# Encoder attention: the transposes of the probabilities in the rounded float type

## The chip, the core and the metric

The kernel runs on one core of one Trainium2 chip. The metric is the time of one launch on the device, in microseconds; less is better.

## The reference

A trunk of two layers over one sequence of 1,024 tokens with 1,024 features, all in float32. In each layer an RMS norm is followed by one projection whose columns feed three groups of attention heads (A: eight query heads on two key/value heads, B: four heads with latent compression, C: four differential heads with two softmax maps each), then an output projection, a residual, and a gated MLP with a width-3 convolution. Cut to the part that the change touches:

```python
p = softmax_f32(logits, scale, v.dtype)            # groups A and B, for each block of 128 queries
o = jnp.einsum('bkgqs,bskd->bqkgd', p, v)

p = jax.nn.softmax(logits + bias, axis=-1)         # group C
a = p[:, :, 0] - lam * p[:, :, 1]
o = jnp.einsum('bhqs,bshe->bqhe', a, v)
```

## The kernel before

**Types.** Matrix products that must be as exact as float32 are made from three products of a rounded type, `F32R` (four bytes, fewer mantissa bits): high × high, low × high and high × low, where "high" is the rounded value and "low" the rounded remainder. A product on plain float32 operands is one call in the code and two instructions on TensorE.

**Stages of a layer.** Projection (lines 1562 to 1671), attention (1748 to 1756), output projection (1777), MLP (1863 to 1879). Attention runs in 32 units for each layer, in the order B (8 units), C (8), A (16): a unit is one head and one half of the queries (512), so four query tiles of 128. Over both layers that is 16 units of B, 16 of C and 32 of A.

**One unit.** For each query tile ("item"; two for each tile in group C, one for each map) TensorE computes the scores against all 1,024 keys into two PSUM banks (L1658), VectorE takes the negated maximum (L1260; in group C L1257, which adds the distance bias too), and ScalarE writes the exponentials to `prob[:, b, m, :]` and their sums to `rsum` (L929). In group C the second map goes to buffers of its own and is mixed into `prob` (L1329 on VectorE, L712 and L714 on GpSimd). Then come eight steps s, one for each 128 keys. In step s:

- TensorE transposes the four 128×128 blocks `prob[:, b, m, s*P:(s+1)*P]`, m = 0 to 3, into one PSUM bank, 4 + s % 2 (L1730). The probabilities are the operand that is loaded as weights, and the identity (128 columns) streams. That is 2,048 transposes in all.
- ScalarE copies the bank to SBUF: in A and B rounded, to `pth` (L991), after which VectorE writes the remainder to `ptl` (L1365); in C as plain float32, to `ptf`.
- Three steps later (`LAG`) TensorE multiplies by the values: in A and B one product with `pth` and one with `ptl` (L1696, L1697), in C one float32 product (L1692).

Once in a unit four more transposes spread the reciprocal sums over the partitions (L1743), with the plain identity.

**Order.** Each engine's order is written out by hand. A unit's eight steps on TensorE are interleaved with the scores of the next unit's items (`STEP_OF`) and the last value products of the unit before; VectorE and ScalarE interleave their maxima and exponentials of the next unit with the remainders and copies of this one in the same way. Scores wait until the exponentials of the item two before have been read out of the banks (`EXP_CREDIT`), a transpose waits until the bank two steps back is free (`transposed_free`), and the first transposes of a unit of C wait for its mixed maps.

**The start.** SP issues the constants (identity included, L469) and the eight tiles of x. TensorE waits for the constants and transposes x as it lands (L1536). ScalarE's first work in the kernel is L824, which writes the first gained tile after VectorE has copied a tile of x.

Of the kernel before, what the change touches and what calls it, by code (L numbers as in the profile page):

```python
# [17 lines left out]
F32R = mybir.dt.float32r  # L18
F16 = mybir.dt.float16
ALU = mybir.AluOpType  # L20
ACT = mybir.ActivationFunctionType
AX = mybir.AxisListType

P = 128
L, T, D = 2, 1024, 1024
# [105 lines left out]
def build(nc, x_in, first_gain, w_in, w_uq, w_ukv, w_out, w_up, w_down, vecs, consts, dist, rope_a, rope_b, out):  # L131
# [11 lines left out]
    ctx = ExitStack()  # L143
    with ctx:
        def sb(stack, name, shape, dt=F32):
            return stack.enter_context(nc.sbuf_tensor(name, shape, dt))


        vec, cst = sb(ctx, "vec", [P, VW]), sb(ctx, "cst", [P, CW])
        gain0 = sb(ctx, "gain0", [P, KT])  # L150
        small = sb(ctx, "small", [P, 10])
        xsum, xroot, xinv = (sb(ctx, n, [P, TT]) for n in ("xsum", "xroot", "xinv"))
        yroot, yinv = sb(ctx, "yroot", [P, TT]), sb(ctx, "yinv", [P, TT])
# [5 lines left out]
        ident, ones, blk = cst[:, C_ID:C_ID + P], cst[:, C_ONE:C_ONE + P], cst[:, C_BLK:C_BLK + P]  # L159
# [40 lines left out]
        vfull0 = sb(ph2, "vfull0", [P, TT, P])  # L200
        prob1b = sb(ph2, "prob1b", [P, 2, T])
        vfull = [vfull0, sb(ph2, "vfull1", [P, TT, P])]
        prob = sb(ph2, "prob", [P, 2, 4, T])
        vst = [sb(ph2, "vst0", [P, TT, P], F32R), vst1]
        nmx = sb(ph2, "nmx", [P, 2, 8])
# [5 lines left out]
        ps = ctx.enter_context(nc.psum_tensor("ps", [P, 8, HALF], F32))  # L211

        def sem(name):
            return ctx.enter_context(nc.semaphore(name))
# [2 lines left out]
        settled = {n: sem("settled_" + n) for n in ("PE", "DVE", "Activation", "Pool", "SP")}  # L217
        const_loaded, vec_loaded = sem("const_loaded"), sem("vec_loaded")
        dve_step = sem("dve_step")

        xt_done, xt_copied, x_root, x_inverted = sem("xt_done"), sem("xt_copied"), sem("x_root"), sem("x_inverted")
        x_in_full = [sem(f"x_in_full{m}") for m in range(TT)]
# [138 lines left out]
        def first_banks(t):  # L361

            return ps[:, 2 * (t % 4):2 * (t % 4) + 2, :]

        def two(ap):

            return ap.rearrange("p (b n) -> p b n", b=2)
# [46 lines left out]
        def own_items(y):  # L414

            return y["items"] - ahead(y) if y else 0
# [375 lines left out]
        def _(act):  # L792
# [12 lines left out]
            def hi_item(l, n, wait=True):  # L805
                it, w = ITEMS[n], wslot(wraw, n % 2)
                act.wait_ge(wraw_full[n % 2], (l * RAWS[n % 2] + raw_dmas(n)) * 16)
                if it == "uq":
                    act.activation(wqh[:, 0, :], w[:, 0:384], ACT.Copy)
                    act.activation(wqh[:, 1, :], w[:, 384:768], ACT.Copy).then_inc(w_hi, 1)  # L810
                elif it == "ukv":
                    act.activation(wkh[:, :], w[:, 0:512], ACT.Copy).then_inc(w_hi, 1)
                else:
                    if wait:
                        act.wait_ge(proj_done, l * NT + it - 1)
                    act.activation(wslot(w0h, it % 2), w, ACT.Copy).then_inc(w_hi, 1)

            act.wait_ge(const_loaded, 32)
            for t in range(KT):
                if t < KT // 2:  # L820
                    act.wait_ge(x_final, t + 1)
                else:
                    act.wait_ge(xt_done, t + 1)
                act.activation(two(xgh[:, t, :]), first_banks(t), ACT.Identity, scale=gain0[:, t:t + 1]).then_inc(xg_hi, 1)  # L824
                if t >= KT // 2:
                    act.activation(two(xT[:, t, :]), first_banks(t), ACT.Copy).then_inc(xt_copied, 1)
                if t < 2:
                    hi_item(0, t, wait=False)
# [703 lines left out]
        @block.tensor  # L1532
        def _(pe):
            pe.wait_ge(const_loaded, 32)
            def first_transpose(t, m):
                return pe.transpose(ps[:, 2 * (t % 4) + m // 4, m % 4 * P:(m % 4 + 1) * P], stage[m][:, t * P:(t + 1) * P], ident)  # L1536

            for m in range(TT):
                pe.wait_ge(x_in_full[m], 16)
                for t in range(KT // 2):  # L1540
                    ins = first_transpose(t, m)
                    if m == TT - 1:
                        ins.then_inc(xt_done, 1)
            for t in range(KT // 2, KT):
                pe.wait_ge(x_final, t - 3)
                pe.wait_ge(xg_lo, t - 3)
                for m in range(TT):
                    ins = first_transpose(t, m)
# [10 lines left out]
            for l in range(L):  # L1559
# [80 lines left out]
                def score_item(x, i):  # L1640
                    it, st, b = x["item0"] + i, stack[x["par"]], x["half"]
                    if i == 0 and x["half"] == 0:
                        g = x["group"]
                        pe.wait_ge(stack_full[x["par"]], (l * LOADED[0] + LOADED0[g] + LOADS[g] + x["pair"] * LOADS[g]) * 16)
                    if x["k"] == 0 and i < 2:
                        pe.wait_ge(z_ready, l * NT + NT - 1 + i)
                    pe.wait_ge(exp_done, l * NS + it - 1 + EXP_CREDIT)
                    qt = i // 2 if x["group"] == "C" else i
                    c0 = b * HALF + qt * P
                    if x["group"] == "A":  # L1650
                        rows, terms = P, ((0, 1), (0, 2))
                    elif x["group"] == "B":
                        rows, terms = 96, ((0, 2), (1, 2), (0, 3))
                    else:
                        rows, terms = P, ((2 * (i % 2), 2 * (i % 2) + 1),)
                    for n, (q, k) in enumerate(terms):
                        for kh in range(2):
                            ins = pe.matmul(score_banks(i)[:, kh, :], st[q][0:rows, c0:c0 + P], st[k][0:rows, kh * HALF:(kh + 1) * HALF],  # L1658
                                            start=n == 0, stop=n == len(terms) - 1)
                    ins.then_inc(scores_done, 1)  # L1660
# [12 lines left out]
                def transposed_free(x, prev, s):  # L1673

                    y, n = (x, s - 1) if s >= 2 else (prev, s + 7)
                    if y is None:
                        return
                    if y["group"] == "C":
                        pe.wait_ge(pt_hi, l * (8 * NU) + y["u"] * 8 + n)
                    else:  # L1680
                        pe.wait_ge(pt_lo, l * (8 * NAB) + y["ab"] * 8 + n + PT_CREDIT)
# [32 lines left out]
                def pe_unit(x, prev, nx, after):  # L1714
                    b = x["half"]
                    for s in range(8):
                        if nx and s in STEP_OF[own_items(nx)]:
                            score_item(nx, STEP_OF[own_items(nx)][s])
                        if after and s in EARLY_STEP_OF[after["group"]]:
                            score_item(after, EARLY_STEP_OF[after["group"]][s])  # L1720
                        if s == 0:
                            if x["group"] == "C":
                                pe.wait_ge(mixed_first, l * (2 * NC * NPM) + NPM * (x["u"] - U_C + 1))
                                pe.wait_ge(mixed, l * (2 * NC * NDM) + NDM * (x["u"] - U_C + 1))
                            else:
                                pe.wait_ge(exp_done, l * NS + x["item0"] + 4 + EXP_CREDIT)

                        transposed_free(x, prev, s)
                        for m in range(4):
                            ins = pe.transpose(ps[:, 4 + s % 2, m * P:(m + 1) * P], prob[:, b, m, s * P:(s + 1) * P], ident)  # L1730
                        ins.then_inc(trans_done, 1)
                        if s >= LAG:
                            value_product(x, s - LAG)
                        elif prev:
                            value_product(prev, 8 + s - LAG)
                        if s == 6:
                            pe.wait_ge(dinv_done, l * NU + x["u"] + 1)
                            if prev and prev["group"] == "C":
                                pe.wait_ge(o_ready, l * NU + prev["u"] + 1 + O_CREDIT)
                            elif prev:  # L1740
                                pe.wait_ge(o_read, l * NAB + prev["ab"] + 1 + O_CREDIT)
                            for m in range(4):
                                ins = pe.transpose(ps[:, 7 - b, m * P:(m + 1) * P], dinv[:, m:m + 1].to_broadcast([P, P]), ident)  # L1743
                            ins.then_inc(norm_done, 1)
                        if x["k"] == NU - 1 and s in (2, 3):
                            sum_squares_c(s - 2)
# [220 lines left out]
```

## Time and profile before

| | |
|---|---|
| Median of 3 runs | 2973.75 us (2973.37 to 2975.53) |
| Profiled execution, own time | 2976.88 us |
| Its span, first to last instruction | 2975.0 us |
| Attention, both layers | 244 to 680 us and 1706 to 2145 us |
| Lengths of steady units | A 11.34 us, B 13.22 us, C 17.36 us |
| TensorE busy over the span | 97% |
| Mean granted TensorE clock | 0.997 of full |

A unit's length is the distance between the first transposes of two units in a row. "PE" is TensorE's products and transposes, "PEld" its weight loads, which overlap them; DVE is VectorE, ACT ScalarE, POOL GpSimd, SP the queue that issues transfers. The busy time of PE contains the depth of its pipeline, so a group's mean duration is longer than what it takes out of the stream; the distance between starts is what it takes. The chain of waits gives that distance.

### The profile page before, as it was taken

How to read it: one execution, taken by the hardware profiler on the slowest of the kernel's cores; microseconds unless marked ns; L12 is line 12 of the kernel's file. 1: busy time of each engine (PE TensorE's matmuls, PEld its weight loads, DVE VectorE, ACT ScalarE, POOL GpSimd, SP SyncE). 2: the span in 40 equal slices, each digit the busy share in tenths (PEclk: the TensorE clock that was granted, in tenths of full speed). 3: DMA queues.
4: the chain of work that ended last, by engine and by line, in shares of the span. 5: the costliest groups of instructions: out<-in, count | busy, mean ns of one | idle time of the engine just before them, and what ended most of it. 6: DMA issues, size and time to landing. Idle time of an engine off the chain costs nothing.

```text
span 2975.0 us, 36854 instructions
## 1 busy us (share of the span) xinstructions
PE 2885.8 (97%) x13552; PEld 2308.7 (78%) x13552; DVE 1996.5 (67%) x2316; ACT 1319.3 (44%) x1843; POOL 462.1 (16%) x243
## 2 busy tenths in 40 slices
PE   7999889999999999999999998899999999999998
PEld 5777656888888888888877785578888888888887
DVE  3987887992465555556678878889716565565555
ACT  4326888993322212221333387889824222212223
POOL 1211332223300000000131123322341000000002
PEclk9999999999999999999999999999999999999999
DMA  5455333432112111111135643234312111112102
GB/s 198 152 170 127 79 82 67 88 78 97 43 60 68 43 42 57 42 42 42 41 133 195 171 98 72 64 86 95 110 43 71 43 56 43 42 42 59 54 29 57
DMA packets 236532, 236.67 MB, mean 80 GB/s; under 512 B 59520, under 2 KB 199680, under 8 KB 236416
## 3 DMA queue, kind: packets, MB, share of 16 engines
q1 hardware_dynamic: 236416, 235.13, 27.9%
q8 instruction: 72, 1.18, 0.2%
q14 instruction: 44, 0.36, 0.0%
HBM read 184.24 MB, written 50.86 MB: 79 GB/s over the span
## 4 chain that ended last, share of the span: by engine, by line
PE 82%; DVE 10%; issue 4%; ACT 3%; DMA 1%; SPq 0%; POOL 0%; ACTq 0%; DVEq 0%
PE ps L1819 31%; PE ps L1834 16%; PE ps L1556 11%; PE ps L1658 8%; PE ps L1730 6%; PE ps L1696 3%; PE ps L1697 3%; DVE ps L1257 2%; PE ps L1692 2%; PE ps L1799 1%; DVE r L1242 1%; PE ps L1743 1%; DVE prob L1329 1%; PE ps L1587 1%; DVE r L1285 0%
## 5 line engine op out<-in xcount | busy, mean ns | idle before, releaser
L1658 PE MATMUL ps<-stack 128*128 128x512 f32 (+1 forms) x1152 | 344.6, 416 | 44.7 <-ACT prob L929 19.1
L1455 DVE TENSOR_TENSOR xT<-ps,xT 128x512 f32<-128x512 f32 x352 | 241.4, 690 | 210.3 <-PE ps L1834 210.0
L1658 PEld LDWEIGHTS ps<-stack 128*128 128x128 f32 (+1 forms) x1152 | 204.8, 189 | 155.7 <-ACT prob L929 51.7
L1730 PEld LDWEIGHTS ps<-cst,prob 128*128 128x128 f32 x2048 | 254.1, 142 | 88.9 <-issue 19.5
L1730 PE MATMUL ps<-cst,prob 128*128 128x128 f32 x2048 | 310.1, 274 | 7.7 <-issue 4.0
L929 ACT ACTIVATE prob<-ps,nmx 128x1024 f32<-128x1024 f32 x256 | 284.6, 1112 | 22.8 <-PE ps L1730 12.3
L1365 DVE TENSOR_TENSOR ptl<-ps,pth 128x512 fp32r<-128x512 f32 x384 | 259.1, 685 | 48.9 <-ACT pth L991 42.1
L1420 DVE SCALAR_TENSOR_TENSOR cv<-u,vec,cv 128x1024 f32<-128x1024 f32 x176 | 225.8, 1283 | 89.0 <-ACT cv L1070 78.7
L1082 ACT ACTIVATE ah<-cv 128x1024 fp32r<-128x1024 f32 x44 | 46.7, 1061 | 528.9 <-DVE cv L1433 528.9
L1819 PE MATMUL ps<-xgh,w0h 128*128 128x512 f32 x704 | 274.9, 390 | 0.0
L1819 PE MATMUL ps<-xgl,w0h 128*128 128x512 f32 x704 | 274.0, 389 | 0.0
L1819 PE MATMUL ps<-xgh,w0l 128*128 128x512 f32 x704 | 274.0, 389 | 0.0
L1260 DVE TENSOR_REDUCE nmx<-ps 128x1 f32<-128x1024 f32 x192 | 233.8, 1218 | 57.7 <-PE ps L1658 56.2
L1070 ACT ACTIVATE cv<-u,vec 128x1024 f32<-128x1024 f32 x88 | 109.6, 1246 | 349.4 <-DVE u L1414 348.6
L991 ACT ACTIVATE pth<-ps 128x512 fp32r<-128x512 f32 x384 | 228.9, 596 | 67.9 <-PE ps L1730 58.9
L1834 PE MATMUL ps<-ah,dnh 128*128 128x512 f32 x640 | 249.2, 389 | 0.0
L1834 PE MATMUL ps<-al,dnh 128*128 128x512 f32 x640 | 249.1, 389 | 0.0
L1834 PE MATMUL ps<-ah,dnl 128*128 128x512 f32 x640 | 249.1, 389 | 0.0
L1819 PE MATMUL ps<-xgl,w1h 128*128 128x512 f32 x640 | 249.1, 389 | 0.0
L1819 PE MATMUL ps<-xgh,w1h 128*128 128x512 f32 x640 | 249.1, 389 | 0.0
L1819 PE MATMUL ps<-xgh,w1l 128*128 128x512 f32 x640 | 249.1, 389 | 0.0
L1414 DVE TENSOR_TENSOR u<-ps,rstd 128x512 f32<-128x512 f32 x176 | 118.4, 687 | 189.8 <-PE ps L1819 189.7
(252 smaller groups left out, 5558.1 us busy)
## 6 DMA issues: line engine op xcount, KB each, us to landing
wraw<-in_w_up SPq DMA_DIRECT2D x88, 512.0 KB, 5.0
draw<-in_w_down SPq DMA_DIRECT2D x22, 1024.0 KB, 4.9
stack<-ka_d SPq DMA_DIRECT2D x64, 256.0 KB, 5.6
wraw<-in_w_in SPq DMA_DIRECT2D x30, 512.0 KB, 4.3
vst<-v_d SPq DMA_DIRECT2D x48, 256.0 KB, 3.8
x_d<-xT SPq DMA_DIRECT2D x2, 4096.0 KB, 17.4
wraw<-in_w_out SPq DMA_DIRECT2D x16, 512.0 KB, 5.2
stack<-qc_d SPq DMA_DIRECT2D x64, 128.0 KB, 3.5
```

The lines of the kernel that those rows point to most:

```text
L929: act.activation(two(dst), score_banks(i), ACT.Exp, bias=nmx[:, b, i:i + 1], scale=scale, accum_out=rsum[:, b, i:i + 1]).then_inc(exp_done, 1)
L991: act.activation((ptf if x["group"] == "C" else pth)[:, s % NPT, :], ps[:, 4 + s % 2, :], ACT.Copy).then_inc(pt_hi, 1)
L1260: dve.tensor_reduce(nmx[:, b, i:i + 1], src, AX.XY, ALU.max, negate=True).then_inc(max_done, 1)
L1365: dve.tensor_tensor(ptl[:, s % NPT, :], ps[:, 4 + s % 2, :], pth[:, s % NPT, :].bitcast(F32), ALU.subtract).then_inc(pt_lo, 1)
L1414: ins = dve.tensor_tensor(u[:, c, 1 + b * HALF:1 + (b + 1) * HALF], ps[:, base + 2 * c + b, :], rstd[:, b * HALF:(b + 1) * HALF], ALU.mult)
L1420: return dve.scalar_tensor_tensor(cv[:, c, :], u[:, c, k:k + T], vec[:, bass.ds(f + (V_CONV + 2 * k * FT + c * FT), 1)], cv[:, c, :], ALU. ...
L1455: ins = dve.tensor_tensor(xs, ps[:, 4 + j % 4, :], xs, ALU.add)
L1556: ins = pe.matmul(outs[b], a, x_[:, b * HALF:(b + 1) * HALF], start=start and n == 0, stop=stop and n == 2)
L1658: ins = pe.matmul(score_banks(i)[:, kh, :], st[q][0:rows, c0:c0 + P], st[k][0:rows, kh * HALF:(kh + 1) * HALF], start=n == 0, stop=n == le ...
L1730: ins = pe.transpose(ps[:, 4 + s % 2, m * P:(m + 1) * P], prob[:, b, m, s * P:(s + 1) * P], ident)
L1819: ins = pe.matmul(ps[:, base + 2 * c + b, :], a[:, o:o + P], x_[:, k, b * HALF:(b + 1) * HALF], start=k == 0 and n == 0, stop=k == KT - 1 ...
L1834: ins = pe.matmul(ps[:, 4 + j % 4, :], a[:, f, t * P:(t + 1) * P], x_[:, slot + f, b * HALF:(b + 1) * HALF], start=n == 0, stop=n == 5)
```

## The change

Three things. An identity of the rounded type, `ident_r`, is made by ScalarE from the loaded one, and TensorE waits for it before its first instruction. A tensor `prob_r` of the rounded type is declared over the bytes of `prob`; nothing is written through it. The transposes of the probabilities read `prob_r` and `ident_r` and write the PSUM bank through a view of the rounded type. The other transposes keep the plain type.

```diff
+        ident_r = sb(ctx, "ident_r", [P, P], F32R)
...
+        same = ExitStack()
+        prob_r = sb(same, "prob_r", [P, 2, 4, T], F32R)
+        same.close()
         prob = sb(ph2, "prob", [P, 2, 4, T])
...
+        ident_rounded = sem("ident_rounded")
...
             act.wait_ge(const_loaded, 32)
+            act.activation(ident_r[:, :], ident, ACT.Copy).then_inc(ident_rounded, 1)
             for t in range(KT):
...
             pe.wait_ge(const_loaded, 32)
+            pe.wait_ge(ident_rounded, 1)
             def first_transpose(t, m):
...
                         for m in range(4):
-                            ins = pe.transpose(ps[:, 4 + s % 2, m * P:(m + 1) * P], prob[:, b, m, s * P:(s + 1) * P], ident)
+                            ins = pe.transpose(ps[:, 4 + s % 2, m * P:(m + 1) * P].bitcast(F32R), prob_r[:, b, m, s * P:(s + 1) * P], ident_r[:, :])
                         ins.then_inc(trans_done, 1)
```

## Rows read from the trace of the kernel before

**Rows 1.** Page, parts 1, 4 and 5: engine totals, lines on the chain, groups of two lines.

```profile
PE 2885.8 (97%) x13552; PEld 2308.7 (78%) x13552; DVE 1996.5 (67%) x2316; ACT 1319.3 (44%) x1843; POOL 462.1 (16%) x243
...
PE ps L1819 31%; PE ps L1834 16%; PE ps L1556 11%; PE ps L1658 8%; PE ps L1730 6%; PE ps L1696 3%; PE ps L1697 3%; DVE ps L1257 2%; PE ps L1692 2%; PE ps L1799 1%; DVE r L1242 1%; PE ps L1743 1%; DVE prob L1329 1%; PE ps L1587 1%; DVE r L1285 0%
...
L1730 PEld LDWEIGHTS ps<-cst,prob 128*128 128x128 f32 x2048 | 254.1, 142 | 88.9 <-issue 19.5
L1730 PE MATMUL ps<-cst,prob 128*128 128x128 f32 x2048 | 310.1, 274 | 7.7 <-issue 4.0
...
L1365 DVE TENSOR_TENSOR ptl<-ps,pth 128x512 fp32r<-128x512 f32 x384 | 259.1, 685 | 48.9 <-ACT pth L991 42.1
```

**Rows 2.** The chain of waits through one unit of group A (start us, us, what).

```profile
by line: PE ps L1658 32.7%; PE ps L1730 30.8%; PE ps L1697 18.3%; PE ps L1696 16.3%; PE ps L1743 3.9%
...
555.31 0.44 PE ps L1730 x4
555.75 0.23 PE ps L1696
...
556.21 0.92 PE ps L1658 x4
```

**Rows 3.** The same, one unit of group B.

```profile
by line: PE ps L1658 42.0%; PE ps L1730 26.5%; PE ps L1697 15.7%; PE ps L1696 14.1%; PE ps L1743 3.3%
```

**Rows 4.** The same, one unit of group C.

```profile
by line: issue 42.5%; DVE ps L1257 18.5%; PE ps L1692 9.9%; PE ps L1658 9.6%; DVE prob L1329 7.8%; PE ps L1730 5.0%; DVE rinv L1324 4.9%; DVE nmx L1257 3.2%; DVE osum L1347 1.9%; ACT prob1a L929 1.3%; DVE rinv L1323 0.9%; DVEq L255 0.1%
...
399.74 0.86 PE ps L1692 x2
```

**Rows 5.** Busy time of each engine in these units (B, C, A), with clock and DMA share.

```profile
core 0: us, PE busy (x) PEld busy (x) DVE busy (x) ACT busy (x) POOL busy (x), PEclk, DMA share, GB/s
298.32:311.54 13.22, 13.22 (x78) 11.06 (x76) 10.76 (x15) 10.99 (x20) 2.56 (x2) 1.00 0.42 101
396.18:413.54 17.36, 15.55 (x68) 9.05 (x69) 15.54 (x30) 14.42 (x27) 6.48 (x3) 1.00 0.44 114
555.15:566.49 11.34, 11.34 (x70) 9.50 (x69) 10.44 (x15) 10.78 (x20) 2.58 (x2) 1.00 0.40 85
```

**Rows 6.** Timeline of weight loads: transposes that start late (two, then all four).

```profile
413.51 0.20 PEld L1730 LDWEIGHTS ps<-cst,prob 128*128 128x128 f32 x2 [0.50 <-issue]
...
413.51 0.42 PEld L1730 LDWEIGHTS ps<-cst,prob 128*128 128x128 f32 x4 [0.50 <-issue]
```

**Rows 7.** Timeline of weight loads: two of the rounded type that start late.

```profile
398.57 0.30 PEld L1658 LDWEIGHTS ps<-stack 128*128 128x128 f32 x2 [1.73 <-ACT prob1a L929]
```

**Rows 8.** Timeline of DVE in a unit of group A.

```profile
557.49 1.19 DVE L1260 TENSOR_REDUCE nmx<-ps 128x1 f32<-128x1024 f32 x1
558.60 1.28 DVE L1365 TENSOR_TENSOR ptl<-ps,pth 128x512 fp32r<-128x512 f32 x2
```

**Rows 9.** Timeline of ACT in a unit of group A.

```profile
556.79 1.12 ACT L929 ACTIVATE prob<-ps,nmx 128x1024 f32<-128x1024 f32 x1
...
557.90 1.21 ACT L991 ACTIVATE pth<-ps 128x512 fp32r<-128x512 f32 x2
559.00 1.11 ACT L929 ACTIVATE prob<-ps,nmx 128x1024 f32<-128x1024 f32 x1
```

**Rows 10.** ACT in one unit of group C by line, what ended its idle time.

```profile
L929 ACT ACTIVATE prob<-ps,nmx 128x1024 f32<-128x1024 f32 x4 | 4.5, 1116 | 1.0 <-PE ps L1730 0.8
```

**Rows 11.** Timeline of the start: issue of the constants, PE's first transposes, ACT.

```profile
0.73 0.40 SPq L469 DMA_DIRECT2D cst<-in_consts  x1
...
6.38 1.08 PE L1536 MATMUL ps<-cst,z 128*128 128x128 f32 x4 [6.38 <-DMA z<-in_x]
...
17.46 1.28 ACT L824 ACT_TABLE_LOAD   x1 [17.46 <-DVE xT L1148]
18.76 1.11 ACT L824 ACTIVATE xgh<-ps,gain 128x1024 fp32r<-128x1024 f32 x1
```

**Rows 12.** DMA issues of the first 30 us: the constants, KB each, us to landing.

```profile
cst<-in_consts SPq DMA_DIRECT2D x1, 195.0 KB, 2.3
```

## The prediction

> **What bounds the kernel now.** I read the page first. TensorE is busy 97% of the span and makes most of the chain that ended last; the transposes of the probabilities, L1730, are 6% of that chain, some 178 of 2975 us [rows 1]. So they are neither hidden nor large, and the question is what one costs in the stream. The group's mean of 274 ns doesn't say, since it contains the pipeline's depth [rows 1]. The chain of waits does: four of them take 0.44 us, 0.109 us each, and the 2,048 together 223 us, of which the 178 lie on the path [rows 1, 2].
>
> Next, who sets the pace of each kind of unit. I took the chain through one steady unit of each group. In A it is TensorE alone, L1730 with 30.8% of 11.34 us, 3.49 us, which is all 32 of a unit's transposes [rows 2]. In B it is TensorE alone as well, 26.5% of 13.22 us, 3.50 us [rows 3]. In C it is the round from scores to maximum to exponential and back, with the mixing; L1730 has 5.0% of 17.36 us, 0.87 us, which is 8 transposes of 32 [rows 4]. The table of busy times agrees: PE has no idle time in A and B, and 1.8 us in a unit of C. It shows also what comes next: in B the other engines are busy 10.76 and 10.99 of 13.22 us, but in A DVE is busy 10.44 and ACT 10.78 of 11.34 us [rows 5].
>
> **The transposes themselves.** The instructions stay the same in number; only the type changes. The trace has no transpose of the rounded type, so its cost is bounded from its two parts.
>
> The stream: a product of the rounded type takes 0.23 us for 512 columns [rows 2], so 0.058 us for 128. A product in plain float32 is two instructions of 0.43 us each [rows 4], so 0.108 us for 128 columns in each, and that is just what a transpose takes now. The plain transpose thus streams two cycles for a column (0.107 us is 256 cycles at 2.4 GHz, the level that the clock column's 1.00 stands for), the rounded product one.
>
> The weight load: where transposes start late, two loads take 0.20 us together with one of 0.14 us in them, so they are 0.06 us apart; the next two are held back to 0.11 us each by the stream [rows 6, 1]. Rounded loads for a product that start late span 0.30 us for two of 0.19, 0.11 us apart [rows 7]. So if the new transpose loads as the present transpose does, the loader allows 0.060 us; if it loads as a rounded product does, 0.11 us, and nothing is gained.
>
> Lower bound 0.060 us, upper bound on a gain 0.109 us (no change), and above that a cost if a short rounded stream takes more passes (rival 3). No row decides between the two ends. A transpose has to carry all four bytes of each element through, which the rounded product doesn't, so I don't expect the whole factor of two; I take the middle of 0.058 and 0.109, 0.083 us, which saves 26 ns for each. Both ends are kept for the range.
>
> The Trainium skill, FP8 and Floating Point Precision, section TensorE Precision Notes, says that true FP32 goes through the array in four passes, while reduced-precision FP32 reads the four bytes and shortens them. Two instructions of 0.43 us against one of 0.23 us [rows 4, 2] agree with that for products. By that rule alone a transpose of the rounded type would be at the lower bound, which is rival 1; whether a transpose counts passes as a product does no row shows.
>
> **What it is worth by unit.**
> - B: 32 × 26 ns = 0.83 us. PE goes from 13.22 to 12.39, still over 10.99 of ACT, so all of it shows. 12 of the 16 units are of this steady kind: 10 us. The other four, at the ends, are held by other things as well; with the first two and the last two of A I give these edges 2 us.
> - A: PE alone would go to 10.51 us. ACT's 10.78 us busy leaves 0.56 us, if all of it were needed. It isn't: busy time counts each instruction's tail, and back to back the next work starts 1.11 us after an exponential's start, 0.01 before the exponential of 1.12 us has ended and with the read of its sum still to end [rows 9]. DVE shows it more clearly: a maximum of 1.19 us is followed after 1.11, and two remainders of 0.685 us [rows 1] end 1.28 us after the first began, so they start 0.60 apart [rows 8]. Its need is 4 × 1.11 + 8 × 0.60 + some 0.7 us for one more addition of 512 columns and a small reciprocal = 9.94 us. Both stay under 10.51, but with little room, and the engines wait for each other in a fixed order. I take 0.65 us, between 0.56 and 0.83, for 30 units: 19.5 us.
> - C: 8 × 26 ns = 0.2 us for 16 units, 3.3 us. These are the transposes behind which an exponential waits, which cost ACT 0.8 us of idle time in a unit [rows 10]. The rest of C's transposes are covered by PE's 1.8 us of idle time and the round beside it; without that cover they would give 0.6 us more for each unit, 10 us.
>
> Together 35 us.
>
> **The copy of the identity and the wait at the start.** The copy is one ScalarE instruction over 128 columns, well below the 1.11 us of one over 1,024 columns. The constants are issued at 0.73 us and land 2.3 us later [rows 11, 12]; the gain, issued next, some half a microsecond after that, about 3.6 us. ScalarE loads its table in 1.28 us before its first activation [rows 11], so `ident_r` is there about 3.6 + 1.3 + 0.3 = 5.2 us. TensorE's first transpose waits for x until 6.38 us [rows 11], so the new wait is hidden with 1.2 us to spare; without that cover it would cost what it is late. Behind it on PE is all of the start. On the other side, the table load now sits at 17.46 us, right before the first gained tile on which everything up to the first projection hangs [rows 11]. With the copy ahead of it the table load moves to 3.6 us, into idle time: −1.3 us, if both functions use the same table, 0 if not. I take −1.3. The semaphore and the two declarations cost nothing: they issue no instruction but one wait, covered as said.
>
> **Sum.** 10 + 2 + 19.5 + 3.3 + 1.3 = 36 us. From the profile's own 2976.88 us that gives 2940.8; the profile lies 3.1 us (0.1%) over the median of the runs, so against the median it is 2937.7: 2938 us.
>
> **Rivals.**
> 1. *The rounded transpose streams at the product's rate* and is held only by its loader, 0.060 us: 49 ns saved for each, 1.57 us in a unit. For it: the product's factor of two. Against: the four bytes. B gives 12 × 1.57 = 19 us, C 0.4 × 16 = 6, the edges 3, the start 1.3. In A the bound moves to DVE and ACT: at most 11.34 − 9.94 = 1.40 us, and more likely 1.0, so 30 us (42 at most). That is 60 us, 2914 (at the extreme 2902).
> 2. *No change in the transposes*: the same two cycles a column, or a loader at 0.11 us. For it: rows 7, and that the present transpose takes exactly the time of half a float32 product whose whole content it must move. Then only the table load is left: 2972.5 us. [...]
> 3. *Slower: a short stream of the rounded type takes more passes.* All rounded products in this trace have 512 columns, so none shows what 128 cost. Four passes would be 4 × 0.058 = 0.23 us, near the 2 × 0.109 of a whole float32 product. Taking 0.217, each transpose costs 0.108 more, 3.46 us a unit: 48 units of A and B give some 160 us, and 16 of C, which absorb 1.8 us of it, some 30: about 3165 us. The place is L1730 in every unit; it decides as soon as a transpose takes more than 0.109 us, since PE has no idle time in A and B.
>
> **How the numbers follow.** The middle case has 0.52, rival 1 0.18, rival 2 0.21, rival 3 0.09. A measurement of this kernel tells about 0.2%, 6 us, from no change. The middle case and rival 1 are faster by more than that: 0.70. Rival 2 is the same: 0.21. Rival 3 is slower: 0.09. The forecast is 2938. The range has to reach rival 2 at its upper end, 2974, and takes in most of rival 1 below, 2908; it leaves out rival 3 and the extreme of rival 1, some 0.13. The middle case alone, with A between 0.56 and 0.83 and the transpose between 0.075 and 0.09, is 2925 to 2952.
>
> **What the profile would show.** The chain through a unit of A should read about 0.33 us for four L1730 in place of 0.44, and the unit 10.5 to 10.8 us; B 12.4; C 17.2. The group of L1730 should have a mean near 250 ns. In A idle time on PE should appear, ended by DVE `ptl` or ACT. ACT's table load should be near 3.6 us and L824 at 17.5. It is wrong if the four still take 0.44 us, if they take 0.24 (then A is short and waits), or if they take 0.9; and in its size if A gains less than 0.56 us, because the fixed order of DVE and ACT costs more than their busy time says.

## The result, and the profile after

The changed kernel took 2959.1 us in the median of 4 runs (2955.6 to 2959.99), against 2974.64 us before: a ratio of 0.9943, 95% interval 0.9927 to 0.9959. So it is faster by 15.5 us, and by less than half of the 36 us that the sum said. Five more runs of it (e12) gave 0.9952 (0.9939 to 0.9966). Its profiled execution took 2959.69 us with a span of 2957.8 us, 17.2 us less than the span before, and a mean granted clock of 0.992 against 0.997.

The page of the changed kernel, parts 1, 4 and 5, beside [rows 1]. The transposes are L1737 now, the value products L1703 and L1704, the scores L1665:

```profile
PE 2869.4 (97%) x13552; PEld 2278.2 (77%) x13552; DVE 1990.9 (67%) x2316; ACT 1317.6 (45%) x1844; POOL 463.3 (16%) x243
...
PE ps L1826 31%; PE ps L1841 16%; PE ps L1563 11%; PE ps L1665 9%; PE ps L1737 5%; PE ps L1703 4%; PE ps L1704 3%; PE ps L1699 2%; DVE ps L1263 2%; PE ps L1806 1%; DVE r L1248 1%; PE ps L1750 1%; PE ps L1594 1%; DVE r L1285 0%; DVE r L1291 0%
...
L1737 PEld LDWEIGHTS ps<-ident_r,prob_r 128*128 128x128 f32 x2048 | 231.8, 142 | 100.0 <-issue 23.5
...
L1737 PE MATMUL ps<-ident_r,prob_r 128*128 128x128 f32 x2048 | 246.4, 244 | 10.1 <-issue 5.8
```

L1737 has 5% of the chain where L1730 had 6%. The line of the view by source gives minimum, median and maximum of a duration in ns; the first fence is the changed kernel, the second the kernel before:

```profile
L1737 PEld LDWEIGHTS ps<-ident_r,prob_r x2048: 137/140/370, 241.6 to 2125.3; 128*128 128x128 f32 x187
L1737 PE MATMUL ps<-ident_r,prob_r x2048: 220/246/628, 241.6 to 2125.3; 128*128 128x128 f32 x187
```

```profile
L1730 PE MATMUL ps<-cst,prob x2048: 269/272/456, 244.1 to 2142.0; 128*128 128x128 f32 x187
```

A transpose that nothing holds up has gone from 269 to 220 ns, 49 ns less. If the latency behind the last column is the same in both, this is the stream: 0.107 us has become 0.058, the rate of a rounded product. The profile models where a product or transpose ends, so these durations alone don't prove it; e2 does, below. The median fell by 26 ns only, since most of them wait inside their duration.

The chain of waits through a steady unit of A in the changed kernel, beside [rows 2]:

```profile
by line: PE ps L1665 33.5%; PE ps L1737 23.8%; PE ps L1703 21.8%; PE ps L1704 18.8%; PE ps L1750 4.0%; issue 0.2%
...
547.42 0.30 PE ps L1737 x4
547.71 0.30 PE ps L1703
548.01 0.23 PE ps L1704
548.24 0.93 PE ps L1665 x4
...
555.13 0.02 issue
555.15 0.53 PE ps L1737 x4
555.68 0.30 PE ps L1703
```

And through one of B, beside [rows 3]:

```profile
by line: PE ps L1665 43.8%; PE ps L1703 19.1%; PE ps L1737 18.8%; PE ps L1704 16.6%; PE ps L1750 3.5%
...
1749.84 0.29 PE ps L1737 x4
1750.12 0.30 PE ps L1703
1750.42 0.23 PE ps L1704
```

Four transposes take 0.29 to 0.30 us in place of 0.44, a little better than the 0.33 forecast. But the product behind them, L1703, takes 0.30 us where L1696 took 0.23. A group of four with its first product took 0.67 us and takes 0.60: 0.07 to 0.08 us saved, not 0.15. In A one group in the unit takes 0.53 us. The same units by engine (A, then B; columns as in [rows 5]):

```profile
547.26:558.24 10.98, 10.96 (x69) 8.89 (x68) 10.33 (x15) 10.64 (x20) 2.56 (x2) 1.00 0.39 84
1749.67:1762.21 12.54, 12.54 (x78) 10.46 (x77) 10.57 (x15) 10.91 (x20) 2.57 (x2) 1.00 0.44 104
```

A lasts 10.98 us here and 10.97 in the mean of the steady ones (11.34 before), B 12.62 in layer 1 and 12.53 in layer 2 (13.21 before), C 17.36 (17.36 before). Why B is 0.09 us shorter in layer 2, no run shows.

Stage by stage, from the first transposes of units in both traces, in us (less is minus):

| stretch | before | after | change |
|---|---|---|---|
| start to the first transpose of attention | 244.1 | 241.6 | −2.5 |
| B, both layers | 116.0 + 115.3 | 112.7 + 112.2 | −6.5 |
| C, both layers | 137.1 + 137.1 | 136.6 + 136.6 | −1.0 |
| A, first 15 units of both layers | 170.7 + 170.7 | 165.7 + 165.6 | −10.1 |
| last unit of layer 1, MLP, projection of layer 2 | 1038.0 | 1040.5 | +2.5 |
| last unit of layer 2 to the end | 845.9 | 846.3 | +0.4 |

Two things in it were not in my sum: A gained half of what I gave it, and stretches without any transpose of the probabilities became longer.

### The profile page after: what moved, and what is told of

It is laid out like the page before. It is cut to its first block, busy times and chain, and to the rows that moved or that the text cites. A ratio compares the mean times of both kernels' runs of the same rounds, so it can differ in the third digit from the quotient of the medians.

```text
span 2957.8 us, 36854 instructions
## 1 busy us (share of the span) xinstructions
PE 2869.4 (97%) x13552; PEld 2278.2 (77%) x13552; DVE 1990.9 (67%) x2316; ACT 1317.6 (45%) x1844; POOL 463.3 (16%) x243
## 4 chain that ended last, share of the span: by engine, by line
PE 83%; DVE 9%; issue 4%; ACT 3%; DMA 1%; SPq 0%; POOL 0%; ACTq 0%; DVEq 0%
PE ps L1826 31%; PE ps L1841 16%; PE ps L1563 11%; PE ps L1665 9%; PE ps L1737 5%; PE ps L1703 4%; PE ps L1704 3%; PE ps L1699 2%; DVE ps L1263 2%; PE ps L1806 1%; DVE r L1248 1%; PE ps L1750 1%; PE ps L1594 1%; DVE r L1285 0%; DVE r L1291 0%
## 5 line engine op out<-in xcount | busy, mean ns | idle before, releaser
L1665 PE MATMUL ps<-stack 128*128 128x512 f32 (+1 forms) x1152 | 346.3, 418 | 44.7 <-ACT prob L935 19.0
L1665 PEld LDWEIGHTS ps<-stack 128*128 128x128 f32 (+1 forms) x1152 | 206.9, 191 | 159.2 <-ACT prob L935 51.4
L1737 PEld LDWEIGHTS ps<-ident_r,prob_r 128*128 128x128 f32 x2048 | 231.8, 142 | 100.0 <-issue 23.5
L1737 PE MATMUL ps<-ident_r,prob_r 128*128 128x128 f32 x2048 | 246.4, 244 | 10.1 <-issue 5.8
```

Source lines behind the costliest of these rows:

```text
L1737: ins = pe.transpose(ps[:, 4 + s % 2, m * P:(m + 1) * P].bitcast(F32R), prob_r[:, b, m, s * P:(s + 1) * P], ident_r[:, :])
```

## Experiments

### e1: the start alone

```diff
-ins = pe.transpose(ps[:, 4 + s % 2, m * P:(m + 1) * P].bitcast(F32R), prob_r[:, b, m, s * P:(s + 1) * P], ident_r[:, :])
+ins = pe.transpose(ps[:, 4 + s % 2, m * P:(m + 1) * P], prob[:, b, m, s * P:(s + 1) * P], ident)
```

> Only the copy of the identity and TensorE's wait for it are kept; all transposes are of the plain type. Theory: the table load leaves the path, the first gained tile comes 1.3 us earlier, and the whole is 1 to 2 us (0.05%) faster than before, which is within the noise. The granted clock is as before (0.997). Rival: the start is worth the 2.5 us by which attention began earlier in the changed kernel's trace; then 2.5 us, and the rest of that kernel's gain shrinks to 14.

Measured: 2973.76 us against 2975.97, ratio 0.9994 (0.9985 to 1.0003), 11 and 15 runs. No difference that can be told from none, as the theory said; the medians are 2.2 us apart, so the rival's 2.5 us isn't excluded either. The timeline of ScalarE at the start of the changed kernel shows the mechanism:

```profile
0.73 1.28 ACT L824 ACT_TABLE_LOAD   x1 [0.73 <-PEq L1968]
3.43 0.31 ACT L824 ACTIVATE ident_r<-cst 128x128 fp32r<-128x128 f32 x1 [1.42 <-DMA gain<-in_first_gain]
16.91 1.11 ACT L830 ACTIVATE xgh<-ps,gain 128x1024 fp32r<-128x1024 f32 x1 [13.16 <-DVE xT L1154]
```

The table load sits at 0.73 us, even earlier than I had put it, since it doesn't wait for the constants. The copy ends at 3.74 us, and TensorE's first transpose starts at 6.03, so the new wait is covered. The first gained tile comes at 16.91 in place of 18.76 us [rows 11]: 1.28 us of this is the table load; the rest is x, which landed earlier in this execution (TensorE's first transpose starts at 6.03 in place of 6.38 us). In e1's own trace the table load sits at 0.73 us too, and the first gained tile comes at 17.26 us. The mean clock was 0.9957 over the 11 runs, and 0.9958 over the 15 of the kernel before. The changed kernel differs from e1 in the type of the transposes alone, so the type makes the rest of the gain, and the fall of the clock with it.

### e2: the last transpose of four plain

```diff
 for m in range(4):
-    ins = pe.transpose(... .bitcast(F32R), prob_r[...], ident_r[:, :])
+    if m < 3:
+        ins = pe.transpose(... .bitcast(F32R), prob_r[...], ident_r[:, :])
+    else:
+        ins = pe.transpose(..., prob[...], ident)
```

> Of each four transposes the last (m = 3) is of the plain type. Theory (exposed load): a rounded transpose takes 0.084 us in the stream, but behind the fourth stands the value product's weight load of 0.108 us, which a rounded transpose doesn't cover and a plain one just does; so a group of four with its first load takes 3 x 0.084 + 0.108 = 0.36 us in both kernels, and the steady unit of B stays at 12.5 to 12.6 us and that of A near 11.0. Rival (even saving): each rounded transpose saves 18 ns and the plain one gives its own back, 8 x 0.018 = 0.15 us a unit; B 12.7 to 12.8.

Measured in one run: 2951.12 us. B's steady units fell to 12.44 us, A's to between 10.86 and 11.02. The even saving is out: a plain transpose in the place of a rounded one cost nothing, and it even gained 0.1 us a unit, which neither theory had. The chain through a unit of B (L1738 the three rounded, L1740 the plain one):

```profile
282.81 0.21 PE ps L1738 x3
283.02 0.13 PE ps L1740
283.15 0.23 PE ps L1703
```

The group is 0.34 us, and the product behind it is back at 0.23: 0.57 us, against 0.60 with four rounded and 0.67 with four plain. The weight loads of the next group, from its second transpose on, show where the 0.03 us come from:

```profile
284.85 0.23 PEld L1738 LDWEIGHTS ps<-ident_r,prob_r 128*128 128x128 f32 x2
285.02 0.14 PEld L1740 LDWEIGHTS ps<-cst,prob 128*128 128x128 f32 x1
285.06 0.21 PEld L1703 LDWEIGHTS ps<-pth,vst 128*128 128x128 f32 x1
285.19 0.19 PEld L1704 LDWEIGHTS ps<-ptl,vst 128*128 128x128 f32 x1
```

The two rounded loads are 0.09 us apart, and the plain one starts 0.08 us behind the second. But the product's load starts only 0.04 us after the plain one: a plain load doesn't hold the loader for the 0.085 us of a rounded one. The third rounded transpose is then held by its own stream alone, and the plain one streams for 0.107 us and covers the product's load of 0.108: 2 × 0.085 + 0.058 + 0.108 + 0.23 = 0.57 us. This settles a rival that my theory didn't name, namely that a rounded transpose simply streams in 0.084 us. Then four rounded ones would take the same 0.60 us, but three and a plain one 3 × 0.084 + 0.107 + 0.23 = 0.59, and B would have stayed near 12.6 us instead of 12.44.

### e3 and e4: each group issued twice

```diff
-for m in range(4):
+for m in (0, 1, 2, 3, 0, 1, 2, 3):
```

e3 does it with plain transposes, e4 with rounded ones; the second four repeat the first, over the same bank.

> Each group of four plain transposes is issued twice over the same bank, so that the price of four more stands alone. Both theories: 8 x 4 x 0.109 = 3.49 us more in a unit of B, 13.21 to 16.70; A 11.34 to 14.8; the whole near 3170 us.

> The same with rounded transposes. Exposed load: the four added ones stand ahead of transposes, not ahead of a product, and take 4 x 0.084 us: 8 x 0.336 = 2.69 us more in a unit of B, 12.6 to 15.3. Even saving at 18 ns: 8 x 4 x 0.090 = 2.9 us more, 15.5. At the loader's 0.060 us it would be 1.9 us more, 14.5. The whole near 3090 us. If rounded transposes lower the granted clock by themselves, it is lower here than in e3 and than 0.992.

Measured in one run each: e3 3162.71 us at a clock of 0.995, e4 3087.53 at 0.993. The chain in B, first e3, then e4:

```profile
302.31 0.87 PE ps L1737 x8
303.19 0.23 PE ps L1703
```

```profile
302.96 0.63 PE ps L1737 x8
303.59 0.30 PE ps L1703
```

Eight plain ones take 0.87 us; eight rounded ones 0.63, and the product behind them 0.30 again. B's steady unit is 16.64 and 15.24 us. The 32 added plain transposes thus cost 3.43 us, 0.107 each, and the 32 added rounded ones 15.24 − 12.6 = 2.6 to 2.7 us, 0.082 to 0.085 each. Where rounded transposes follow each other, one saves 24 ns, close to the 26 of the prediction; the first group saves 0.6 to 0.7 us a unit where four times that rate says 0.8. What is missing is the exposed load at the group's end, once for each group and not for each transpose. e4's clock of 0.993 isn't below the changed kernel's 0.990 to 0.994, so the fall of the clock doesn't grow with the number of rounded transposes, as far as one run can tell.

### e5: VectorE relieved

The second product of A and B reads `pth` once more in place of `ptl`, so the low part of the probabilities is left out and the high part counted twice; the remainder is computed for 128 of 512 columns. The output is no longer that of attention, but TensorE has the same number and shapes of instructions.

```diff
-dve.tensor_tensor(ptl[:, s % NPT, :], ps[:, 4 + s % 2, :], pth[:, s % NPT, :].bitcast(F32), ALU.subtract)
+dve.tensor_tensor(ptl[:, s % NPT, 0:P], ps[:, 4 + s % 2, 0:P], pth[:, s % NPT, 0:P].bitcast(F32), ALU.subtract)
...
-pe.matmul(ps[:, 6 + b, :], v[:, s, :], ptl[:, s % NPT, :], start=False, ...)
+pe.matmul(ps[:, 6 + b, :], v[:, s, :], pth[:, s % NPT, :], start=False, ...)
```

> The changed kernel, but VectorE writes the remainder ptl for 128 of 512 columns only, and the second value product of groups A and B reads pth in its place: the low part of the probabilities is left out, TensorE's instructions stay the same in number and shape. Theory (A waits for VectorE): the 0.4 us in each unit of A in which TensorE's transposes wait for ptl goes, and A falls from 10.97 to 10.75 us or a little less, which is 11.34 less eight times the 0.074 us that a group of four saves in B; B stays at 12.5 to 12.6. Rival (A's transposes save less by themselves): A stays at 10.9 to 11.0.

Measured in one run: 2947.86 us at a clock of 0.992. A fell from 10.97 to 10.71 us (every second unit of layer 2 10.79), B stayed at 12.62. This shows the second half of A's loss: with VectorE's remainders cut short, A gives the same 0.6 us a unit as B. The waits of the changed kernel over units of A, 497 to 650 us, then the same of the kernel before over as long a stretch, 503 to 656 us (us in total, times, longest):

```profile
PEld ps L1737 <- DVE ptl L1371: 5.7, 14, 0.4
```

```profile
PEld ps L1730 <- DVE ptl L1365: 2.2, 13, 0.2
```

It was 0.2 us a unit and is 0.4. VectorE's timeline in the unit shown above has the place:

```profile
553.68 0.69 DVE L1356 TENSOR_TENSOR osum<-ps,osum 64x512 f32<-64x512 f32 x1
554.40 0.69 DVE L1371 TENSOR_TENSOR ptl<-ps,pth 128x512 fp32r<-128x512 f32 x1
555.01 1.21 DVE L1266 TENSOR_REDUCE nmx<-ps 128x1 f32<-128x1024 f32 x1
```

The remainder of step 4 starts at 554.40 us, behind an addition for the unit before (L1356), and the transposes of step 6, which need its bank, start at 555.15 us. In e5 no such wait stands in the list, and VectorE waits in turn:

```profile
DVE nmx L1266 <- PE ps L1665: 23.4, 36, 1.0
DVE ptl L1371 <- ACT pth L997: 16.3, 42, 0.8
```

### e7: the addition moved

```diff
-if s == 3 and prev:
+if s == (4 if x["group"] == "A" else 3) and prev:
     sum_output(prev)
```

> The changed kernel with one step of VectorE moved in group A: the addition of the two halves of the previous unit's output (0.69 us) stands in step 4, behind the remainder of that step, in place of step 3, ahead of it. Theory: the transposes of step 6 wait for that remainder, which the addition holds up; with it moved, the wait of 0.4 us a unit falls to 0.1 or less and A goes from 10.97 to 10.75 to 10.8 us. Rival (VectorE or ScalarE is simply full in A): the wait appears at another step and A stays above 10.9.

Measured in one run: 2958.51 us. A did not fall: its units go through 10.9, 11.1, 11.2 and 11.35 us in turn, 11.13 in the mean, worse than the 10.97 of the changed kernel. The rival stands. The waits over 497 to 650 us:

```profile
PEld ps L1737 <- DVE ptl L1371: 10.1, 27, 0.6
DVE ptl L1371 <- ACT pth L997: 8.8, 27, 0.6
ACT prob L935 <- DVE nmx L1266: 8.0, 14, 0.6
```

The wait for `ptl` has grown from 5.7 to 10.1 us, and ScalarE's exponentials wait 8.0 us for VectorE's maxima, a wait that the changed kernel doesn't list. VectorE and ScalarE are busy 10.3 to 10.6 of 10.97 us, and this move of 0.69 us of work made them late elsewhere; that much the run shows. That no order of them is better, it doesn't.

### e6: C with plain transposes

```diff
+if x["group"] != "C": (rounded)  else: (plain)
```

> Rounded transposes in A and B, plain ones in C. C's steady units lie at 17.36 us with either type, so by the chain nothing is lost. Theory (clock): with rounded transposes TensorE does less in the stretches of C in which it waits anyway, and the clock is held at half for longer around them (12 of the changed kernel's 44 us); with plain ones there the mean clock goes back from 0.992 to 0.994 to 0.995 and the time falls to 2954 to 2956 us. Rival (the clock falls at the edges and in A and B, whatever C does): 0.992 and 2958 to 2960 us.

Measured: 2960.13 us (2957.64 to 2963.22), ratio 0.9949 (0.9935 to 0.9963), clocks of 0.991 to 0.994, 0.9932 in the mean. The clock lies between what the theory and the rival said, and the time didn't fall. C's steady units are the same to 0.04 us with either type, and its last unit, in which the scores of A already run, takes 14.15 us, where it took 13.59 with rounded ones and 14.55 before. Of C's own units the type matters in that one alone, and there the rounded one is right.

The profiled execution loses 2 us more in a place that has nothing to do with the types: the second units of B take 14.12 and 14.07 us, against 13.15 and 13.09 in the changed kernel's. e12, which is the changed kernel again, has 14.13 us there. In both, a VectorE instruction over a single column (L1320) lasts 2.4 us, about what one of GpSimd's two beside it takes. Here it is in e12, then in the changed kernel's first trace:

```profile
260.43 4.72 POOL L743 TENSOR_TENSOR w0l<-wraw,w0h 128x1024 fp32r<-128x1024 f32 x2 [46.67 <-ACT w0h L1024]
260.43 2.40 DVE L1320 TENSOR_TENSOR small<-small,vec 128x1 f32<-128x1 f32 x1
```

```profile
257.29 4.79 POOL L743 TENSOR_TENSOR w0l<-wraw,w0h 128x1024 fp32r<-128x1024 f32 x2 [43.50 <-ACT w0h L1024]
257.29 0.16 DVE L1320 TENSOR_TENSOR small<-small,vec 128x1 f32<-128x1 f32 x1
```

2.40 us against 0.16 for the same instruction, though it starts together with GpSimd's in both, and about 1 us lost in each layer. Why it happens in one execution and not in the other isn't shown. So e6 neither confirms the clock theory nor refutes it.

### e8: three changes together

e2's pattern in A and B, plain in C as in e6, and the addition moved as in e7.

> Three together: in A and B the first three transposes of four rounded and the last plain, in C all plain, and VectorE's addition moved in A. By the unit lengths: B 12.44 (as in e2), A 11.34 - 8 x 0.091 = 10.61 where nothing waits, 10.65 to 10.75 expected; so 12 x 0.77 + 30 x 0.65 + 3 at the edges + 1.5 at the start = 33 us less than before, near 2942 us, ratio 0.989. If the clock stays at 0.992, 4 to 6 us more.

Measured: 2958.79 us (2958.15 to 2960.69), ratio 0.9947 (0.9933 to 0.996). It carries the cost of e6 and of e7: B is at 12.44, but A at 11.1 us. Its clock is 0.993 to 0.995, 0.9944 in the mean, the highest of the timed kernels with rounded transposes. Like e6 it leaves C plain, but its A is slower too, so what raised the clock isn't separated.

### e9 to e12: the pattern timed, its edges, the reciprocal sums, and the changed kernel again

e9 is e2 timed. e10 adds to its condition that a unit is not among the first or last two:

```diff
-if m < 3:
+if m < 3 and x["k"] not in (0, 1, NU - 2, NU - 1):
```

e11 gives the four transposes of the reciprocal sums the same pattern, with `dinv_r` a rounded view of `dinv`:

```diff
 for m in range(4):
-    ins = pe.transpose(ps[:, 7 - b, m * P:(m + 1) * P], dinv[:, m:m + 1].to_broadcast([P, P]), ident)
+    if m < 3:
+        ins = pe.transpose(ps[:, 7 - b, ...].bitcast(F32R), dinv_r[:, m:m + 1].to_broadcast([P, P]), ident_r[:, :])
+    else:
+        ins = pe.transpose(ps[:, 7 - b, ...], dinv[:, m:m + 1].to_broadcast([P, P]), ident)
```

> The kernel of e2 (three rounded transposes and a plain one in all groups), timed. By e2's unit lengths 12 x 0.77 in B, 28 x 0.40 in A, 1.1 for the last unit of C in both layers, 3 at the edges and 1.5 at the start: 27 us less than before, 2948 us, less what the clock takes. Theory (the clock takes 0.45 us for each us at half): a mean clock of 0.993 against 0.996 takes 18 us more at half, 4 to 8 us, so 2951 to 2955 us. Rival (the clock costs nothing that can be seen): 2948.

> As e9, but all plain in the first two and the last two units of a layer, where TensorE waits for other reasons and the half clock is seen. Theory (rounded transposes at these edges bring the clock down): the mean clock goes back to 0.995 or 0.996, and the time is 2 to 4 us under e9 though four units a layer give back 0.4 to 0.7 us each. Rival (the lower clock comes with any faster attention, or from C): the clock stays at 0.993 and the time is 2 to 4 us over e9.

> As e9, and the four transposes of the reciprocal sums in each unit in the same pattern, three rounded and one plain. They saved 0.09 us a group where TensorE sets the pace: 12 x 0.09 = 1 us in B for sure; in A, where e9 waits for VectorE, between 0 and 28 x 0.09 = 2.5 us. So 1 to 3.5 us under e9, ratio to before 0.991.

> The changed kernel itself, on the chip of the other three: the spread of its time and of its clock. Expected 2955 to 2960 us at a clock of 0.992 to 0.994, 4 to 8 us over e9; if the half clock costs 0.45 us per us, runs of this kernel with a lower clock are slower by 1.3 us per 0.001.

| | median us | ratio to before | mean clock of its runs |
|---|---|---|---|
| e9 | 2953.64 (2949.26 to 2957.29) | 0.9927 (0.9914 to 0.9941) | 0.9926 |
| e10 | 2957.99 (2953.38 to 2958.97) | 0.9937 (0.9923 to 0.995) | 0.9934 |
| e11 | 2947.95 (2947.21 to 2952.86) | 0.9908 (0.9893 to 0.9923) | 0.9932 |
| e12 | 2961.65 (2959.1 to 2965.86) | 0.9952 (0.9939 to 0.9966) | 0.9910 |

e9's time is where the theory had it, and all its runs lie over the rival's 2948 and under e12's lowest. e12 itself came out just beyond its forecast in time and in clock. e11 has the lowest median of the study, from 4 runs: 26.8 us under the kernel before and 13.7 under the changed one in e12. By the timed runs it can't be told from e9, whose interval overlaps; the units of the profiles show the gain. Its B is 12.32 to 12.35 us and its A 10.77 to 10.91, 0.1 us less than e9 in both, although A waits for VectorE.

What the half clock costs can be read from runs of the same code. e9's runs with 0.994 took 2953.45 and 2949.26 us, those with 0.991 2957.29 and 2956.95: 5.8 us for 0.003, which is 18 us at half speed, 0.32 us for each. The nine runs of the changed kernel give more, 2.4 us for 0.001 by a straight line, which is 5.9 us at half speed, 0.40 for each. (My forecast of 1.3 us for 0.001 was a slip: at 0.45 for each it should have read 2.7.) And a unit shows it without a mean: the first unit of B is the same code in e7 and e12. Here it is in e7, then in e12 (the column behind POOL's is the granted clock):

```profile
242.61:255.49 12.88, 11.44 (x70) 9.48 (x71) 9.82 (x13) 9.27 (x17) 0.00 (x0) 1.00 0.74 199
```

```profile
242.09:259.14 17.05, 15.78 (x71) 12.73 (x70) 10.00 (x13) 9.27 (x17) 0.00 (x0) 0.66 0.52 144
```

12.88 us at a clock of 1.00, 17.05 us at 0.66, where 0.34 below full is 68% of 17.05 us at half, 11.6 us: 0.36 us lost for each. e2 has both cases in one execution, the first units of B in layer 1 and in layer 2:

```profile
241.18:257.14 15.96, 14.57 (x71) 11.77 (x70) 10.17 (x13) 9.21 (x17) 0.00 (x0) 0.77 0.55 146
1692.33:1705.16 12.83, 11.39 (x71) 9.37 (x72) 9.86 (x13) 9.22 (x17) 0.00 (x0) 1.00 0.85 228
```

That is 3.13 us for 7.3 us at half, 0.43 for each. In the changed kernel's own profile both first units of B have 14.43 us, 1.55 over e7's. These pairs lie between 0.32 and 0.45; those from whole runs are rough, since their clocks are known to 0.001 only. e10 didn't bring the clock back: its first units of B took 13.96 and 14.08 us against 15.98 and 14.84 in e9, but the stretches from the last unit of A on stayed as long (1039.6 and 846.9 us against 1038.4 and 846.0). 0.9934 against 0.9926 is no difference by these few runs, and the median is 4.3 us over e9 with ranges that overlap, which is nearer to the rival. That rounded transposes at the edges bring the clock down, my theory, isn't confirmed.

## Why the prediction was wrong

- **What bounds each kind of unit** was right for A and B. B gave all that TensorE saved. C's steady units gave nothing, where I had read 0.2 us from the chain; the 1.0 us of C come from its last units, less what the first ones lost. Why the transposes on C's chain gave nothing, no run shows.
- **A transpose in the stream at 0.083 us** was right in size (0.082 to 0.085 by e4), but by luck: it was chosen as a middle, for the reason that a transpose has to carry all four bytes, and no run shows that this reason plays any part. What lies behind it is neither of my two cases. The stream has the rounded product's rate, 0.058 us, as in rival 1 (e2). What paces it is the weight load, which I had read off the plain transposes at 0.060 us. The timeline of weight loads in the changed kernel, where they start late as in [rows 6], shows that of the rounded type:

```profile
555.14 0.23 PEld L1737 LDWEIGHTS ps<-ident_r,prob_r 128*128 128x128 f32 x2 [0.45 <-DVE ptl L1371]
```

  Two loads, one of 0.14 us, end after 0.23 us: they are 0.09 us apart, not 0.06. The load of the rounded transpose is the slower one, and sets the 0.084 us. The Trainium skill, TensorE: Matmul & The Clock Gate, section Weight-path perf modes — Fast Weight Load (FWL) and DoubleRow, gives the fast load to types other than FP32; if the rounded type counts as one of these, these rows disagree, since in transposes the plain type's load is the quicker one. The Trainium skill, TensorEngine Tiling (Array Packing), section Gotcha 2: Feature Incompatibilities, names the transpose mode for FP32 and FP32R input alike. It says nothing of their speed, and here that is not the same: 0.084 against 0.107 us in a stream.
- **The step that failed first: 32 × 26 ns in a unit.** It priced the transposes and left out the instruction behind them. The first product's weight load takes 0.108 us and can start only when the last transpose streams. A plain transpose, 0.107 us, covered it; a rounded one, 0.058, doesn't. So a group saves 0.074 us and not 0.104. I had both rows ([rows 7] for the load) and used the load only as a bound on the transpose. Measured: 0.59 to 0.68 us a unit in B where I said 0.83.
- **A at 0.65 us** was the second: 0.37. Of 0.83 the exposed load takes 0.2 (e5: 0.63 is left), and waits for the remainders take 0.26 (e5 against the changed kernel). I had taken 0.18 off for the fixed order on a gain that was too large to begin with, and named 0.56 as the lower end if busy time were needed in full. That end was no bound: VectorE, busy 10.33 of 10.98 us, made TensorE wait before it was full. The sum also took 30 units of A besides four at the edges, which makes 34 of 32; with 28 it would have been 1.3 us less.
- **The clock** isn't in the sum at all. Nine runs of the changed kernel have 0.990 to 0.994, 0.9917 in the mean, against 0.9958 before and 0.9957 in e1. The difference, 0.004 of 2960 us, is 24 us more at half; at 0.32 to 0.45 us for each it costs 8 to 11 us. It is seen in the first units of B, in the stretches behind attention (+2.5 and +0.4 us in the table), and in the spread of the runs. The types are its cause, since e1 differs from the changed kernel in nothing else; whether directly or through the faster attention that they make isn't separated. Why the clock falls where it does stays open; e6 and e10 tried two places, and neither settled it.
- **The start** was right in what it named: 1.3 us forecast, 1.28 us of table load moved, 2.2 us measured in e1 with an interval that reaches from 4.5 us faster to 0.9 slower. The table load went to 0.73 us and not to 3.6, and the identity was ready at 3.74 us and not at 5.2.
- **The sum in the end**, against the span before: start 2.5 (1.3 forecast), B 6.5 (10 and part of the edges), A 10.1 (19.5), C 1.0 (3.3), behind attention −2.9 (0). That is 17.2 us. The time lay inside the stated range, and the direction was right; the size was more than twice too large.

## What to carry to other kernels

Price an instruction on TensorE with its neighbour. In these traces the distance between two starts is the larger of the stream of the first and the weight load of the second: 0.107 us between plain transposes (the stream), 0.084 between rounded ones (the load), 0.108 from a rounded one to a product (the load), 0.23 from a product on (the stream). So a faster stream can uncover the load behind it. Where it does, it can pay to keep the last one of the group slow: three rounded transposes and a plain one, 0.57 us with the product, beat four of either type, 0.60 and 0.67. And where the bottleneck engine's time shrinks towards that of engines which are busy over 90% (here 10.3 and 10.6 of 10.97 us), don't take their busy time as the floor; in a fixed order they can be late before they are full.

## What the runs showed of the hardware

- A transpose of the rounded float type streams 128 columns in 0.058 us and the plain one in 0.107 (220 and 269 ns in all), but its weight load occupies the loader for 0.084 to 0.09 us, against 0.060 or less for the plain one. In a row they are 0.082 to 0.085 and 0.107 us apart.
- The mean granted clock fell from 0.996 to 0.992 with the type of 2,048 transposes alone, at unchanged instruction counts, and half clock cost 0.32 to 0.45 us for each us of it.
- In the changed kernel and in e1 ScalarE's table load ran at 0.73 us, ahead of the wait for the constants; in the kernel before, where the first activation stands behind a wait for VectorE as well, it ran at 17.46 us, after that wait.
- A VectorE instruction over one column that started together with a GpSimd instruction lasted 2.40 us in two executions (e6, e12) and 0.16 in the changed kernel's first.
